# Seven half-block products in place of eight in the dense feed-forwards of two chained transformer models

## The edit

Let A be the weights of a unit and B its tokens, each cut into four half blocks: 128 output features by half of the depth, and half of the depth by 128 tokens. Instead of eight products of half blocks (in the kernel before they are joined in pairs, as matmuls of 256 columns), the mixed unit computes seven, by Strassen's scheme in Winograd's form: four sums of weights and four sums of tokens are computed ahead, and the seven products are summed at the end. All sums are on VectorE; ScalarE copies one product out of PSUM. Of the eleven up blocks, blocks 2, 4, 6, 8 and 10 are done so (two units each, whose weight sums are computed together), and of the four down units the second and third. The third weight sum is written over its place in the ring.

A mixed unit takes two banks, and the units of the feed-forwards go round through six banks instead of two. VectorE computes the weight sums of a pair before it works off the last unit of the block ahead. Modulation columns of the last layer move from the feed-forwards of the second model into the token mixer of its second layer. The core of the diff:

```diff
+          "n_add", "c_add", "t_mix", "w_mix")
+FF_BANKS = (0, 1, 2, 5, 6, 7)
+UP_MIXED = (2, 4, 6, 8, 10)
+DOWN_MIXED = (1, 2)
...
+    def s_unit(S, parts, rhs, evac, load, free, pair=0):
+
+
+        u = unit(parts, rhs, evac, load, free, mode="S")
+        u.update(bank=(ff_bank(), ff_bank()), S=S, mix=state["mixed"], pair=pair, sums=u["g"] - pair)
+        state["mixed"] += 1
+        return u
...
-            out.append(unit([(c, DK, 512, 0, 0)], "h", ea, [c], []))
-            out.append(unit([(c, DK, 512, 256, 0)], "h", eb, [], [c]))
+            parts = [[(c, DK, 512, col, 0)] for col in (0, 256)]
+            if i in UP_MIXED:
+                pair = [s_unit(S, parts[0], "h", ea, [c], [])]
+                pair.append(s_unit(S, parts[1], "h", eb, [], [c], pair=1))
+                if i == UP_MIXED[0]:
+                    out.insert(-1, ph("t_mix", S=S, rhs="h"))
+                out.insert(-1, ph("w_mix", unit=pair[0]))
+                out += pair
+            else:
+                out.append(unit(parts[0], "h", ea, [c], []))
+                out[-1]["bank"] = ff_bank()
+                out.append(unit(parts[1], "h", eb, [], [c]))
+                out[-1]["bank"] = ff_bank()
...
+            if i in DOWN_MIXED:
+                out.append(s_unit(S, parts, rhs, evacs(i), cs, cs))
+            elif i < 3 or not split:
                 out.append(unit(parts, rhs, evacs(i), cs, cs))
+                out[-1]["bank"] = ff_bank()
...
-        out[0]["kready"] = {kt - 4: ("hid", before - 2), kt - 2: ("hid", before)}
+                for u in out[-2:]:
+                    u["bank"] = ff_bank()
+        out[0]["kready"] = {kt - 2 - 2 * i: ("hid", before - 2 * i) for i in range(4)}
         return out
...
+    def mixes(S, downs, slots):
+
+
+        for n, i in enumerate(DOWN_MIXED):
+            at = slots.setdefault(i - 1 if n else -1, [])
+            at[0:0] = [ph("w_mix", unit=downs[i])] if n else [ph("t_mix", S=S, rhs="hid"), ph("w_mix", unit=downs[i])]
...
             plan.extend(spread(items, adas(0, 40, 48) + adas(1, 0, 28)))
-            downs = down_units("f2", (), 22, "hid", lambda i: evac("resid", l, 40, 2 * i), last, True)
+            downs = down_units("a0f", "f2", (), 22, "hid", lambda i: evac("resid", l, 40, 2 * i), last, True)
             slots = {0: adas(1, 28, 32), 1: adas(1, 32, 36)}
+            mixes("a0f", downs, slots)
             mid = leave("a1m", downs[:3], downs[3:], 6, slots, 2, 1, "a1_mix_g", 0, "a")
+            plan.extend(slots.pop(-1, []))
             plan.extend(score(downs, slots))
...
-        if l == 0:
-            rest = adas(2, EARLY_MODS, 48)
-            for j, it in zip((2, 3, 4, 5) + tuple(22 + 22 * j // (len(rest) - 4) for j in range(len(rest) - 4)), rest):
-                slots[j].append(it)
+        rest = adas(2 + l, EARLY_MODS, 48)
+        for j, it in zip((2, 3, 4, 5) + tuple(22 + 22 * j // (len(rest) - 4) for j in range(len(rest) - 4)), rest):
+            slots[j].append(it)
...
-        plan.extend(spread(items, adas(3, 0, 34) if l == 0 else adas(3, 42, 48)))
-        downs = down_units("down", (l,), 22, "hid", lambda i: evac("resid", L, 40, 2 * i), last, l == 0)
+        plan.extend(spread(items, adas(3, 0, 16) if l == 0 else []))
+        downs = down_units(f"b{l}f", "down", (l,), 22, "hid", lambda i: evac("resid", L, 40, 2 * i), last, l == 0)
         slots = {}
         if l == 0:
-            slots = {0: adas(3, 34, 38), 1: adas(3, 38, 42)}
+            slots = {0: adas(3, 16, 20), 1: adas(3, 20, 24)}
...
+            def mixed_unit(it):
+                g, (one, two) = it["g"], it["bank"]
+                sums = it["sums"]
+                a, (sum1, sum2, sum4) = quads(it)
+                b11, b12, b21, b22 = four(it["rhs"])
+                t1, t2, t3, t4 = TOKENS[it["S"][0], it["rhs"]]
+                k_half = 4 if it["rhs"] == "h" else KD
+
+                def product(bank, at, weights, tokens):
+                    for k in range(k_half):
+                        last = mm(hbank(bank)[:, at, :], weights[:, k, :], tokens[:, k, :], start=(k == 0),
+                                  stop=(k == k_half - 1))
+                    return last
+
+                if one in ev:
+                    need(ev[one])
+                ev[one] = ("evac_one", g)
+                for c, *_ in it["parts"]:
+                    pe.wait_ge(slot_loaded[c["slot"]], w.at("loaded", c["n"]))
+                product(one, 0, a[0][0], b11)
+                product(one, 1, a[0][1], b21)
+                if two in ev:
+                    need(ev[two])
+                ev[two] = ("evac", g)
+                need(("t_mix", it["S"], it["rhs"]))
+                product(two, 3, a[1][1], t4)
+                need(("mixed", sums, 1))
+                product(two, 0, sum1, t1)
+                need(("mixed", sums, 2))
+                product(one, 2, sum2, t2).then_inc(tensor_done, w.step(("unit_one", g)))
+                need(("mixed", sums, 3))
+                product(two, 1, a[1][0], t3)
+                need(("mixed", sums, 4))
+                product(two, 2, sum4, b22).then_inc(tensor_done, w.step(("unit", g), *[("used", c["n"]) for c in it["free"]]))
...
+            def mixed_unit(it):
+                e, g = it["evac"], it["g"]
+                need(("unit_one", g))
+                if it["mix"] >= 2:
+                    need(("evac_one", it["before"]))
+                A(firsts[it["mix"] % 2], hbank(it["bank"][0])[:, 0, :], ACT.Copy).then_inc(scalar_done, w.step(("first", g)))
+                need(("evac", g))
+                if e[0] == "glu_a":
+                    silu = R["silu"][:, 2 * (e[1] % 2):2 * (e[1] % 2) + 2, :]
+                    A(silu, silu, ACT.Silu).then_inc(scalar_done, w.step(("glu_a", g)))
...
+                    b = 4 * (i % 2) + (2 if e[0] == "fir_b" else 0)
+                    for j in range(2):
+                        tile = (0 if e[0] == "fir_a" else 22) + 2 * i + j
+                        A(R["fir"][:, b + j, :], R["raw"][:, 2 * (it["mix"] % 2) + j, :], ACT.Identity,
+                          bias=col(f"b{l}_fb", tile), scale=col(f"b{l}_fw", 2 * 44 + tile)).then_inc(scalar_done, w.step(("fir_0", g)))
...
+            def t_mix(it):
+                S, rhs = it["S"], it["rhs"]
+                b11, b12, b21, b22 = four(rhs)
+                t1, t2, t3, t4 = TOKENS[S[0], rhs]
+                if rhs == "h":
+                    need(("h", S, 0, 3), ("h", S, 1, 3), ("h", S, 1, 7))
+                else:
+                    dve.wait_ge(vector_done, w.now())
+                V.tensor_tensor(t1, b12, b11, ALU.subtract).then_inc(vector_done, w.step())
+                V.tensor_tensor(t3, b22, b12, ALU.subtract).then_inc(vector_done, w.step())
+                dve.wait_ge(vector_done, w.now() - 1)
+                V.tensor_tensor(t2, b22, t1, ALU.subtract).then_inc(vector_done, w.step())
+                dve.wait_ge(vector_done, w.now())
+                V.tensor_tensor(t4, b21, t2, ALU.subtract).then_inc(vector_done, w.step(("t_mix", S, rhs)))
...
+            def mixed_unit(it):
+                e, g, (one, two) = it["evac"], it["g"], it["bank"]
+                if e[0] == "glu_a":
+                    out = R["silu"][:, 2 * (e[1] % 2):2 * (e[1] % 2) + 2, :]
+                elif e[0] == "glu_b":
+                    out = R["hid"][:, 2 * e[1]:2 * e[1] + 2, :]
+                else:
+                    out = R["raw"][:, 2 * (it["mix"] % 2):2 * (it["mix"] % 2) + 2, :]
+                out = out.rearrange("p a t -> p (a t)").rearrange("p (b n) -> p b n", n=P)
+                need(("first", g))
+                V.tensor_tensor(out[:, 0:2, :], firsts[it["mix"] % 2].unsqueeze(1).to_broadcast([P, 2, P]),
+                                hbank(one)[:, 1:3, :], ALU.add).then_inc(vector_done, w.step(("evac_one", g)))
+                need(("unit", g))
+                dve.wait_ge(vector_done, w.now())
+                V.tensor_tensor(sums, out[:, 1:2, :].to_broadcast([P, 2, P]), hbank(two)[:, 0:2, :], ALU.add).then_inc(
+                    vector_done, w.step())
+                dve.wait_ge(vector_done, w.now())
+                V.tensor_tensor(out[:, 1:3, :], sums, hbank(two)[:, 2:4, :], ALU.add).then_inc(vector_done, w.step())
+                V.tensor_tensor(out[:, 3, :], sums[:, 1, :], hbank(two)[:, 0, :], ALU.add).then_inc(
+                    vector_done, w.step(("evac", g)))
...
+                elif e[0] in ("fir_a", "fir_b"):
+                    if e[0] == "fir_a":
+                        waiting.append(it)
+                    else:
+                        fir_rest(waiting.pop())
+                        fir_rest(it)
+                elif e[0] == "resid":
+                    _, layer, at, t0 = e
+                    dve.wait_ge(vector_done, w.now())
+                    for j in range(2):
+                        x = R["x"][:, t0 + j, :]
```

(180 more changed lines are left out.)

## The program it belongs to

```python
def swiglu(h, w1, w3, w2):                       # first model, layer 0
    return (jax.nn.silu(h @ w1) * (h @ w3)) @ w2

def channel_mixer(h, w_up, ffn_dw_w, ffn_dw_b, w_down):   # second model, both layers
    u = causal_depthwise_conv(h @ w_up, ffn_dw_w, ffn_dw_b)   # three taps
    a, b = jnp.split(u, 2, axis=-1)
    return (jax.nn.silu(a) * b) @ w_down
```

## The kernel as it stood

| what | value |
|---|---|
| median of three runs | 2732.5 us (2732.47 to 2736.7) |
| the profiled execution's own time | 2735.79 us |
| its span in the trace | 2733.7 us |
| TensorE (PE) busy | 2660.8 us, 97% |
| VectorE (DVE) busy | 994.9 us, 36% |
| ScalarE (ACT) busy | 498.7 us, 18% |
| memory traffic, mean over the span | 259 GB/s |

### One profiled run, no edit

How to read it: one execution, slowest core, us unless ns; L and a number is a source line. 1 busy time by engine, 2 the same in 40 slices (tenths; PEclk the granted TensorE clock), 3 DMA queues, 4 the chain that set the end, 5 groups by cost and what they waited for, 6 DMA issues and landing times. The chain is left out here.

```text
span 2733.7 us, 49669 instructions
## 1 busy us (share of the span) xinstructions
PE 2660.8 (97%) x21830; PEld 2066.6 (76%) x21830; DVE 994.9 (36%) x2238; ACT 498.7 (18%) x960; POOL 93.8 (3%) x181
## 2 busy tenths in 40 slices
PE   7999999999989999999899999999999999999999
PEld 6788988978955546656646648788988997889888
DVE  2655432366521101101101104676555235744330
ACT  3322100232210000000000003333121024231110
POOL 0000111000100000000000000000011000000000
PEclk9999999999989999999999999999999999999999
DMA  9536665554569998999999985335576543234432
GB/s 378 197 131 246 237 261 216 227 212 162 185 276 406 412 386 374 425 426 412 424 427 410 425 375 231 125 147 183 208 275 239 226 171 139 93 128 157 170 116 100
DMA packets 70342, 706.90 MB, mean 259 GB/s; under 512 B 7792, under 2 KB 8048, under 8 KB 31600
## 3 DMA queue, kind: packets, MB, share of 16 engines
q1 hardware_dynamic: 44640, 610.92, 55.5%
q0 software_dynamic: 25488, 92.81, 9.4%
HBM read 702.65 MB, written 1.05 MB: 257 GB/s over the span
## 5 line engine op out<-in xcount | busy, mean ns | idle before, releaser
L996 PE MATMUL psum<-hT,ring 128*128 128x256 f32 x4544 | 994.7, 380 | 0.2 <-DVE hT L1795 0.2
L996 PEld LDWEIGHTS psum<-hT,ring 128*128 128x128 f32 x4544 | 859.8, 190 | 122.1 <-ACT work L1552 2.0
L1242 PE MATMUL psum<-ring,work 128*32 128x256 f32 x6720 | 374.8, 385 | 23.2 <-DMA ring<-in_m 23.2
L1242 PEld LDWEIGHTS psum<-ring,work 128*32 128x32 f32 x6720 | 236.2, 111 | 159.4 <-issue 32.6
L996 PE MATMUL psum<-work,ring 128*128 128x256 f32 x1624 | 353.1, 379 | 0.0
L996 PEld LDWEIGHTS psum<-work,ring 128*128 128x128 f32 x1624 | 308.2, 190 | 42.6 <-ACT work L1552 0.7
L2187 DVE TENSOR_TENSOR work<-work,psum 128x256 f32<-128x256 f32 (+1 forms) x84 | 32.6, 388 | 480.2 <-ACT work L1578 480.2
L2230 DVE CUSTOM_DVE_ANT_0 mod_in<-mod_in,c_rows,cols 128x1024 f32<-128x1024 f32 x152 | 190.8, 1278 | 43.8 <-DMA mod_in<-in_mods 40.5
L2357 POOL DMA_DIRECT2D mod_in<-in_mods x176 | 93.0, 529 | 2460.5 <-DVE ada L2230 2415.1
L1011 PE MATMUL psum<-hT,ring 128*128 128x128 f32 x1408 | 164.0, 278 | 3.0 <-DVE hT L1844 1.9
L1011 PEld LDWEIGHTS psum<-hT,ring 128*128 128x128 f32 x1408 | 162.3, 195 | 3.5 <-DVE hT L1844 2.0
(11 more groups left out here) (250 smaller groups left out, 2026.9 us busy)
## 6 DMA issues: line engine op xcount, KB each, us to landing
ring<-in_m SPq DMA_DIRECT2D x112, 2048.0 KB, 16.1
work<-in_m SPq DMA_DIRECT2D x56, 2048.0 KB, 17.2
ring<-in_w_in SPq DMA_DIRECT2D x46, 2048.0 KB, 8.2
mod_in<-in_mods POOLq DMA_DIRECT2D x176, 512.0 KB, 6.0
ring<-in_up SPq DMA_DIRECT2D x22, 2048.0 KB, 8.2
ring<-in_f SPq DMA_DIRECT2D x11, 2048.0 KB, 8.8
ring<-in_down SPq DMA_DIRECT2D x16, 1408.0 KB, 7.1
ring<-in_w_o SPq DMA_DIRECT2D x8, 2048.0 KB, 8.8
```

The costliest lines, as they stand in the source:

```text
L996: last = mm(gbank(it["bank"])[:, j, :], wt[:, k, col0 + j * P:col0 + (j + 1) * P], rhs[:, k0 + k, :], start=(n == 0), stop=(n == total - 1))
L1242: last = mm(o[32 * j:32 * j + 32, at * T:(at + 1) * T], picked[n][:, k, 32 * part:32 * part + 32], wts[j // 2][:, k, j % 2 * T:(j % 2 + 1) ...
```

## A guess before measuring

The prediction took TensorE to bound the feed-forwards: thirty mixed up units save 14 us and six down units 8 us, sum 22 us, less 1 us for waits at the seams, giving 2712 us, range 2705 to 2723 us.

## Timing with the edit

Faster: a run takes 1.0% less time than it did.

With the change the kernel takes 2705.66 us (median of four runs, 2702.61 to 2707.74) against 2732.48 us for the kernel before, 26.8 us less. The ratio is 0.9897 with a 95% interval of 0.9882 to 0.9912, so by the ratio the gain is 28 us, between 24 and 32 us.

What follows compares the result with a forecast made beforehand.

Steps and rivals of the forecast that it cites:

- TensorE alone sets the pace: Where the change acts, TensorE has no idle time, a plain unit starting every 6.91 us; VectorE and ScalarE only follow.
- The price of a narrow pass: In mixed units, 115 ns per 128-column pass: up unit 6.91 to 6.44 us, down unit 19.0 to 17.7 us.
- The allowance of 1 us for waits at the seams: 1 us taken off the forecast gain of 22 us for waits at the seams.
- VectorE has room: In the second model's feed-forwards, two blocks hold some 17 us of VectorE work against 27 us of TensorE.
- The token sums and the first weight sums of the down units: Before the down units, about 13 us of VectorE sums fit under the first, plain down unit of 19 us.
- narrow passes are dearer per column: In a mixed up unit, an eighth fewer multiplications gives only 0.47 us, as narrow passes cost more per column.
- The way to the other side: Mixed units wait for VectorE's sums, 125 ns passes, 0.4 us waiting per unit; kernel about 2750 us; chance of slower 0.07.

## Afterwards

### Why the prediction was right in direction and too small

The main cause of the gain: each mixed unit runs seven half-block products in place of eight, on the engine that is busy without a gap, and the extra sums lie wholly beside it. The mixed up unit took 6.25 us instead of 6.905 us, the mixed down unit 17.20 us (445.24 to 462.44 us in the trace) instead of 18.99 us; 30 x 0.65 + 6 x 1.79 = 30.2 us, and the six feed-forward stages together became 30.3 us shorter. With plain units and everything else of the change the kernel took 2736.18 us against 2735.6 us before, so nothing else in it gives time. With an eighth product in each mixed unit it took 2745.62 us, 12 us more than before by the ratio. The forecast was 2712 us, the result 2705.66 us against 2732.48 us before: the mechanism was right, and one term of its sum had the wrong size.

- That TensorE alone sets the pace in the feed-forwards was right: its busy time equals the length of the up stages, 138.1 of 138.1 us before and 131.6 of 131.6 us after.
- The price of a narrow pass (a record of 128 columns) was the step that failed, and it explains the miss. The forecast took 115 ns per record, so 6.44 us for a mixed up unit and 17.7 us for a mixed down unit, and came to 22 us for the stages; the trace shows 111.6 ns, 6.25 us and 17.20 us. 2604 records (30 x 56 + 6 x 154) times 3.4 ns are 8.9 us; 22 + 8.9 is 31 us, and the stages gave 30.3 us.
- Where the 115 ns came from: they were the busy time of two groups of records, which work on the token halves, divided by their counts. The text ahead of the prediction calls that quotient the pace; it is too high, for two reasons that the trace before shows. A group's busy time counts at the end of each run of records the last one's full modelled duration, 275 ns, though the next work starts 112 ns after it began; the 352 records of the down group stand in six runs, which adds 6 x 0.163 / 352 = 2.8 ns to each. And the larger group held entries at less than the full clock: its 128 records at the second model's start took 16.26 us at a mean granted clock of 0.89 of full speed, and 14.95 us at 1.00 in the trace after. A run of that group inside a stage went at 111.7 ns (104 records from 283.49 to 295.11 us) in the trace before already, and that was the row to take (its two lines stand below). The page "Perfetto Trace Analysis" of the Trainium skill, section "Tensor Engine Instruction (MATMUL, LD_WEIGHTS)", says that the profiler's end of a matmul is an estimate and not observed. No run here shows when a matmul really ends; the rows show only that most records last 275 ns at 64 columns as at 128, and that they overlap.

```profile
283.49 11.78 PE L1011 MATMUL psum<-hT,ring 128*128 128x128 f32 x104
295.11 138.30 PE L996 MATMUL psum<-hT,ring 128*128 128x256 f32 x640
```

- The allowance of 1 us for waits at the seams was not needed: the trace shows no wait of TensorE in the six stages.
- That VectorE has room was right. It worked 157 us more in these stages. Two blocks of the second model's first feed-forward held 19.5 us of it (2035.70 to 2062.02 us), where the forecast had 17 us, against 26.3 us of TensorE. A pair's four weight sums were ready about 5 us before TensorE asked for them, after three of a unit's seven products. The token sums and the first weight sums of the down units took 12.6 us, where the forecast had 13 us, and ended at 2119.37 us, 0.5 us before the unit that uses them began. VectorE has little room left in the second model's first up stage: 98.7 of 131.6 us are busy.
- That narrow passes are dearer per column was right: 111.6 ns for 128 columns against 215.8 ns for 256, that is 107.9 ns for each 128; with eight products the mixed unit took 7.15 us against 6.905 us for the plain one. The forecast gave no reason. With 64 columns in place of 128 in 34 of the 36 mixed units, a unit took the same 6.25 us and the kernel 2704.86 us: a pass with 128x128 weights has a floor of 111.6 ns at 64 columns as at 128, and passes of 256 columns lie above it. That the floor is the weight load itself is argued, not shown apart: every pass has a load of its own, loads follow each other at the same pace, and their records, 192 ns each, overlap. A fixed cost of any record it is not: in the mixture of experts, where the weights of a record are 128x32, 384 records of 256 columns took 20.72 us (851.77 to 872.49 us in the trace before), 54 ns each. The page "TensorE: Matmul & The Clock Gate", section "LDWEIGHTS (loading the stationary operand)", of the Trainium skill gives a load as its columns divided by 1.2, in ns; for 128 columns that is an estimate of 107 ns, near the 111.6 ns here.
- The way to the other side, a slower kernel of about 2750 us with passes at 125 ns and 0.4 us of waits per unit, did not come about: fresh sums as weights cost what weights from the ring cost, 0.893 us for a product of 8 records with either.

Between the 30.3 us of the stages and the 29.9 us of the spans lie differences outside the change that nearly cancel. The first up stage began 0.5 us earlier in the profiled run after. From the end of the first feed-forward's units for all tokens to the start of the second model it took 2.7 us longer (1165.2 to 1167.9 us). TensorE's waits do not explain it: it was idle 52.3 us there before and 51.3 us after, and busy 3.6 us longer. In two slices of 100 us, from 1200 and from 1400 us, the granted clock was 0.98 after and 1.00 before; whether that is the cause was not tested. From there to the second model's first up stage the run after was 1.8 us faster, 1.3 us of it in the 128 records told above, at the higher clock. The 24 modulation columns moved into the last token mixer cost nothing there: from the norm's first sums, which end the feed-forward before it, to the next up stage it took 331.9 us in both.

### What to carry to other kernels

Trading multiplications for additions paid here, where TensorE had no gaps in the feed-forwards and VectorE was 36% busy, but the unit to count in is the matmul record with weights of its own, not the column: once a product is at the floor, cutting it narrower gives nothing (64 columns cost as much as 128 here). So count the passes of each form, price them start to start inside one unbroken run of the trace, and check first what the narrow form alone costs; here eight narrow products lose 3.5% against the wide unit and seven win 9.5%. A group's busy time divided by its count overprices short runs and mixes in entries at a lower clock.

### What the runs showed of the hardware

Passes of 32-bit floats with 128x128 weights follow each other at 0.1116 us with 64 and with 128 columns, sixteen of 8 columns fit the same pace (1.85 us with the last one's end, and 3.58 us at half the granted clock), and at 256 columns the pace is 0.2158 us; so from 128 columns down to these nothing is gained, and at 256 the floor no longer shows. Waits of TensorE on sums that are already there cost nothing measurable: a mixed up unit has five of them between its products, which a plain one has not, and its seven products of 8 records still came at 0.893 us, 8 x 0.1116.
